# Reordering the start of attention in a decoder layer: gate weight split, last rotation, fourth pooling group

**Profile.** How to read it: one execution, slowest core, us unless ns; L and a number is a source line. 1 busy time by engine, 2 the same in 40 slices (tenths; PEclk the granted TensorE clock), 3 DMA queues, 4 the chain that set the end, 5 groups by cost and what they waited for, 6 DMA issues and landing times.

```text
span 2222.2 us, 34778 instructions
## 1 busy us (share of the span) xinstructions
PE 2105.7 (95%) x12281; PEld 1626.4 (73%) x12282; DVE 1507.1 (68%) x1565; ACT 1239.7 (56%) x1418; POOL 601.9 (27%) x586
## 2 busy tenths in 40 slices
PE   7989999989999769999999999999999999999993
PEld 5757888856888647777777777777777777777772
DVE  5554337456334648887767877677889877878873
ACT  4374235348223246776555665565777766767754
POOL 2260000326100323232222222222333343233231
PEclk9989999989999779999999999999999999999997
DMA  8202326320333189999888988888999998999975
GB/s 265 79 17 68 99 93 230 93 56 16 100 97 128 69 297 358 373 371 316 272 291 281 321 315 287 269 318 298 343 374 373 365 315 300 334 318 352 372 260 175
DMA packets 222069, 536.50 MB, mean 241 GB/s; under 512 B 19689, under 2 KB 100746, under 8 KB 221946
## 3 DMA queue, kind: packets, MB, share of 16 engines
q1 hardware_dynamic: 195514, 481.57, 60.3%
q0 software_dynamic: 24784, 52.25, 9.2%
q10 hardware_dynamic: 1712, 1.90, 0.4%
HBM read 495.43 MB, written 38.92 MB: 240 GB/s over the span
## 4 chain that ended last, share of the span: by engine, by line
PE 54%; issue 3%; DVE 3%; ACT 2%; DMA 2%; SPq 0%; ACTq 0%; DVEq 0%; POOLq 0%
PE banks L1730 28%; PE banks L1735 14%; PE banks L1748 7%; PE banks L1713 2%; DVE w_lo_e L1601 2%; ACT w_hi_e L1463 2%; PE banks L1741 1%; PE banks L1718 1%; PE banks L1753 1%; DVE a_lo L1612 1%; DVE raw_e L1698 0%; DMA raw_e<-in_w_up 0%; DMA x_rows<-y,entries 0%; DMA x_rows<-glu,entries 0%; DMA x_rows<-y_s,entries 0%
## 5 line engine op out<-in xcount | busy, mean ns | idle before, releaser
L1601 DVE TENSOR_TENSOR w_lo_e<-raw_e,w_hi_e 128x2048 fp32r<-128x2048 f32 x384 | 872.3, 2289 | 237.2 <-ACT w_hi_e L1463 237.0
L1463 ACT ACTIVATE w_hi_e<-raw_e 128x2048 fp32r<-128x2048 f32 x384 | 727.5, 1911 | 120.6 <-PE banks L1735 89.5
L1730 PE MATMUL banks<-w_hi_e,x_hi 128*128 128x512 f32 x1024 | 334.3, 408 | 2.8 <-ACT w_hi_e L1463 2.3
L1730 PE MATMUL banks<-w_hi_e,x_lo 128*128 128x512 f32 x1024 | 322.8, 396 | 0.0
L1735 PE MATMUL banks<-w_lo_e,x_hi 128*128 128x512 f32 x1024 | 282.1, 397 | 1.3
L491 DVE TENSOR_TENSOR w_lo_m<-raw_m,w_hi_m 128x2048 fp32r<-128x2048 f32 (+2 forms) x54 | 113.6, 2103 | 205.1 <-ACT w_hi_m L481 205.0
L1735 PEld LDWEIGHTS banks<-w_lo_e,x_hi 128*128 128x128 f32 x1024 | 192.3, 189 | 51.9 <-DVE w_lo_e L1601 8.3
L1730 PEld LDWEIGHTS banks<-w_hi_e,x_lo 128*128 128x128 f32 x1024 | 194.1, 190 | 45.4
L1730 PEld LDWEIGHTS banks<-w_hi_e,x_hi 128*128 128x128 f32 x1024 | 184.5, 190 | 49.7 <-ACT w_hi_e L1463 8.3
L764 PE MATMUL banks<-h_hi,w_hi_m 128*128 128x512 f32 x496 | 196.5, 396 | 5.6 <-DVE h_lo L1210 2.9
L765 PE MATMUL banks<-h_lo,w_hi_m 128*128 128x512 f32 x496 | 193.2, 390 | 0.0
(11 more groups left out here) (279 smaller groups left out, 3107.1 us busy)
## 6 DMA issues: line engine op xcount, KB each, us to landing
raw_e<-in_w_up SPq DMA_DIRECT2D x256, 1024.0 KB, 10.7
raw_e<-in_w_down SPq DMA_DIRECT2D x128, 1024.0 KB, 9.1
raw_m<-in_w_in SPq DMA_DIRECT2D x40, 512.0 KB, 5.3
raw_m<-in_w_in SPq DMA_DIRECT2D x10, 1024.0 KB, 7.2
raw_m<-in_w_attn_br SPq DMA_DIRECT2D x16, 512.0 KB, 4.0
raw_m<-in_w_out SPq DMA_DIRECT2D x8, 1024.0 KB, 5.0
xs<-in_x SPq DMA_DIRECT2D x12, 512.0 KB, 5.9
raw_m<-in_w_pool_br SPq DMA_DIRECT2D x16, 256.0 KB, 4.5
```

The lines of the kernel that those rows point to most:

```text
L1463: nc.scalar.activation(w_hi[:, h, :], raw[:, r, :], ACT.Copy).then_inc(hi_done, 1)
L1601: nc.vector.tensor_tensor(w_lo[:, h, :], raw[:, r, :], w_hi[:, h, :].bitcast(F32), ALU.subtract).then_inc(lo_done, 1)
L1730: nc.tensor.matmul(ps[:, bank + c, :], m[:, 2 * s + i, :], whi[:, i, 512 * c:512 * c + 512], start=s == 0 and i == 0 and which == 0, stop= ...
```

**Timings so far.**

| what | value |
|---|---|
| time, median of three runs (range) | 2224.76 us (2222.48 to 2227.43) |
| the profiled execution, its own time | 2223.91 us |
| its span | 2222.2 us |
| TensorE busy | 2105.7 us, 95% of the span |
| VectorE busy | 1507.1 us, 68% |
| ScalarE busy | 1239.7 us, 56% |
| GpSimd busy | 601.9 us, 27% |
| TensorE busy in 108 to 128 us, where attention of the first half begins | 11.93 us of 20.00, granted clock 0.66 |
| TensorE busy in 128 to 158 us, attention under way | 30.00 us of 30.00, granted clock 1.00 |

**Computes.**

```python
h = rmsnorm(x, norm1_g)
proj = einsum('bsd,de->bse', h, w_in) + b_in      # q | k | v | u_pool | g_attn | g_pool
q, k = partial_rope(q, positions), partial_rope(k, positions)
y_attn = sliding_window_gqa(q, k, v, attn_sinks) @ w_attn_br   # window 128, 16 heads, 2 kv heads, sinks
# pooling: per group g of 128 columns, window w in (2, 4, 8, 16)
#   pooled_g = (sum of the last w rows) / count - u_g ; mixed_g = pooled_g @ pool_w[g]
y_pool = multiscale_causal_pool(u_pool, pool_w, pool_scale) @ w_pool_br
merged = sigmoid(g_attn) * y_attn + sigmoid(g_pool) * y_pool
x = x + merged @ w_out
x = x + moe_ffn(rmsnorm(x, norm2_g), ...)         # 32 experts, top 4, clamped SwiGLU
out = rmsnorm(x, normf_g)
```

**Patch.** ScalarE and VectorE split slot `GATE0` one step earlier, right after the last q tile instead of after u3. ScalarE issues the transfers for the rotation of the last q tile one step earlier too. The reciprocal of unit 1 moves from behind the mask of unit 2 to just ahead of it. On GpSimd the fourth pooling group is cut in two: its window sums come ahead of the scaling of unit 1, the rest between the scalings of units 1 and 2. The instructions are the same in number and size.

```diff
 # ScalarE, loop over projection tiles ti
-                if ti == slot_last[s] and s + 2 < GATE0:
+                if ti == slot_last[s] and s + 2 <= GATE0:
                     hi_part(act, hf, s + 2)
...
                     for g in range(2 * unit, 2 + unit):
                         mixed_hi(hf, g)
-                    if unit:
-                        hi_part(act, hf, GATE0)
-                if ti - 1 in ROPED:
+                if ti - 1 in ROPED and ti < EARLY:
                     move_pairs(hf, ROPED.index(ti - 1))
+                if ti == EARLY - 1:
+                    move_pairs(hf, ROPED.index(ti))
 # GpSimd
-            pooling((0, 1, 2))
+            def window_sum(g):
+                w = POOL_WINDOWS[g]
+                src, n, i = u[:, g, :], 1, 0
+                while n < w:
+                    lo = 2 * n - 1
+                    st.link(nc.gpsimd.tensor_tensor(win[i % 2][:, lo:], src[:, lo:], src[:, lo - n:HIST + HALF - n], ALU.add))
+                    src, n, i = win[i % 2], 2 * n, i + 1
+                return src
+
+            def pooled_from(g, src):
+                st.link(nc.gpsimd.tensor_scalar(pooled[:, g, :], src[:, HIST:], 1.0 / POOL_WINDOWS[g], None, ALU.mult))
+                st.link(nc.gpsimd.tensor_tensor(pooled[:, g, 0:HIST], pooled[:, g, 0:HIST],
+                                                fix[:, bass.ds(hf, 1), HIST * g:HIST * g + HIST].rearrange("p a n -> p (a n)"), ALU.mult))
+                st.link(nc.gpsimd.tensor_tensor(pooled[:, g, :], pooled[:, g, :], u[:, g, HIST:], ALU.subtract))
+
+            def keep_history(g0, g1):
+                nc.gpsimd.tensor_copy(u[:, g0:g1, 0:HIST], u[:, g0:g1, HALF:HALF + HIST]).then_inc(hist_done, 1)
+
+            for g in range(3):
+                pooled_from(g, window_sum(g))
+            keep_history(0, 3)
             for m in range(UNITS):
-                if m == 2:
+                if m == 1:
                     pool.wait_ge(proj_evac, hf * NPE + U3_AT + 1)
-                    pooling((3,))
+                    sums = window_sum(3)
+                elif m == 2:
+                    pooled_from(3, sums)
+                    keep_history(3, 4)
 # VectorE, loop over projection tiles ti
                     mask_unit(hf, unit)
                     if unit:
-                        invert(hf, unit - 1)
+                        invert(hf, 0)
+                    else:
+                        lo_part(dve, hf, GATE0)
                     for g in range(2 * unit, 2 + unit):
                         mixed_lo(hf, g)
-                    if unit:
-                        lo_part(dve, hf, GATE0)
+                if ti == NPE - 1:
+                    invert(hf, 1)
...
             for n in range(2, UNITS + 4):
                 if n < UNITS:
                     mask_unit(hf, n)
-                if n <= UNITS:
+                if 3 <= n <= UNITS:
                     invert(hf, n - 1)
```

More of the change, by code:

```diff
@@ L1000, in _ @@
                     pool.wait_ge(x2_stored[t], 16)
[L1002 to L1017, removed]
```

**Estimate beforehand.** TensorE was taken to bound the kernel nearly everywhere except at attention's start, where it waits for GpSimd. Scaling unit 2 7.4 us sooner in each half summed to 14.8 us, nothing added for the clock: 2210 us, range 2205 to 2216.

**After the run.** The kernel needs nearly the same time, 0.32% less.

The changed kernel takes 2217.19 us (median of 7 runs, 2214.59 to 2220.70) against 2224.94 us before (7 runs): a ratio of 0.9968, 95% interval 0.9958 to 0.9978. That is 7.8 us faster, clear of noise, but only half of the 14.8 us that were forecast, and outside the forecast range.

The account below looks back on a forecast made before the run.

Parts of the forecast that it names:

- The forecast's opening reading: Whole kernel: TensorE bounds it nearly everywhere, except where attention begins, idling 5.41 and 5.06 us there for GpSimd's scaling of unit 2.
- What gains: GpSimd at attention's start: the window sums, about 4.7 us, move into its idle time of 7.75 us before unit 1's scaling.
- The early gate split ... leaves under 1 us of slack before the scores of unit 1, so nothing is added.: Before unit 1's scores: the split costs ScalarE about 2 us and VectorE 2.29 us during u3's product, adding nothing.
- The idle time of 7.75 us that the sums were to fill: GpSimd before unit 1's scaling: 7.75 us idle, to take the sums from about 104.5 to near 109.3.
- That is 7.4 us sooner ... Sum: 2 x 7.4: GpSimd scales unit 2 at 113.8 instead of 121.16; with the same wait in both halves, 14.8 us gained.
- the clock term: TensorE at unit 2's transposes: a shorter gap might keep the clock up, 1 to 2 us more per half; not expected.
- Unit 1's reciprocal ... should be ready by 108: VectorE: no longer behind the 2.29 us low part of the gate weights, so unit 1's scaling runs 109.3 to 110.4.
- sums of 4.7 us: GpSimd's window sums of the fourth pooling group: about 4.7 us, from about 104.5 to near 109.3.
- The rival that I named: Units 0 and 1: TensorE stalls before v's product, reciprocal slips 6 to 7 us; about 2225 or 2230 us; within 0.2%: 0.05.

**Why the prediction was right in its direction and wrong in its size.**

The change made the kernel 7.8 us faster (ratio 0.9968), where 14.8 us were forecast, 2210 us with a range of 2205 to 2216. The forecast's opening reading, that TensorE bounds the kernel nearly everywhere else, was too wide: before the change it was busy only 30.8 of 60 us in 740 to 800 us as well. The change doesn't touch that stretch.

- **What gains: right.** I said that the window sums of the fourth pooling group would leave the path of attention's unit 2. With the group put back in one piece and all else as changed, the kernel took 2223.27 us, within 0.2% of before. The cut is the source of the gain.
- **The step that failed: "The early gate split ... leaves under 1 us of slack before the scores of unit 1, so nothing is added."** I priced the early split of the gate weights by the time it takes on ScalarE and VectorE alone and put its effect on everything else at nothing. TensorE's work on the projections was indeed not held up. But the end of the split is also what sets a weight slot free, and so the 1 MB load of the next gate weights moved from 109.07 to 100.19 us of the first half, into the small transfers that swap the rotation pairs of the seventh q tile. VectorE waited 4.14 us for them; unit 1's mask and unit 0's reciprocal stand behind that rotation, and unit 0's scaling came at 109.46 in place of 103.27 us. Of these 6.2 us, 1.7 lay ahead of the change's first step, 1.2 came from ScalarE issuing the transfers later, behind its own part of the split, and 3.3 from the transfers landing late. The idle time of 7.75 us that the sums were to fill was no longer there.
- **This collision is the main cause of the missing gain, shown.** With that load alone held back until the transfers had landed, the kernel took 2211.97 us (ratio 0.9941), 5.2 us less than with the change as it is; the stretch from the last q tile's eviction to the first gate product then shrank by 7.1 and 7.4 us in the two halves, against 2.7 and 4.5 us with the change as it is and 7.4 forecast for each. With the last rotation's transfers put back in their old place instead, it stayed at 2217.54 us, so the small transfers' delay does not come from each other.
- **A second step that failed: "That is 7.4 us sooner ... Sum: 2 x 7.4".** I took the time by which GpSimd would scale unit 2 sooner as TensorE's gain. But TensorE waited for that scaling only 5.41 and 5.06 us, so without the clock that wait could give 10.5 us at most, and another wait took over: in the changed kernel no transposes wait for GpSimd, and TensorE waits 4.72 and 3.18 us for unit 2's maximum on VectorE, which stands behind the last rotation (1.44 and 2.09 before). TensorE in the two stretches from the last q tile's eviction to the first gate product, with the same 1145 matmuls in each kernel:

| kernel | idle, first and second half | idle, sum | busy, sum |
|---|---|---|---|
| before | 8.47 and 8.76 us | 17.2 us | 152.7 us |
| the change | 6.21 and 4.79 us | 11.0 us | 151.8 us |
| the change, load held back | 3.54 and 3.30 us | 6.8 us | 148.6 us |

- **With the load held back the time lies inside the forecast range (2211.97 us in 2205 to 2216), but in part by luck.** Of its 14.5 us in the two stretches 10.4 are idle time, about the most that the wait for GpSimd had to give. The other 4.1 us are the same matmuls in less busy time, which is the clock term, of which I said "I expect it still to fall" and which the sum put at nothing. In 108 to 128 us the granted clock was 0.66 before, 0.74 with the change and 0.91 with the load held back as well. In the second half of that last kernel four transposes took 0.66 us from unit 2 on, where before they did from unit 4 on.
- **A term mis-sized: "Unit 1's reciprocal ... should be ready by 108" and sums of 4.7 us.** The sums and the last rotation now run beside each other and both slow: rotation steps of 0.69 us took 1.33 to 1.64, the last three sums 4.19 in place of 3.54 (5.3 us with the first one, against the forecast 4.7), and the reciprocal came at 116.37, not before the sums' end at 115.8. With the load held back and that rotation all but left out, the same stretches shrank by a further 2.9 us in sum, 1.5 of them idle time of TensorE.
- **The rival that I named** had the earlier split delay the steps of units 0 and 1 so that unit 1's reciprocal slips by 6 to 7 us. Against the 108 us of the forecast it slipped by 8.4, of which 1.7 lay ahead of the change's first step: 6.6 us, the size that I had named. But it slipped by way of a DMA and the slowed last rotation and not of the stall that I described, and TensorE's projection of v was not held up. I gave this side too little: a range to 2220 would have been honest.

The collision agrees with the Trainium skill, "DMA: Bandwidth & Descriptors", section "Issuing engines are not separate DMA queues": transfers started from different engines run on the same 16 DMA engines and interleave. Here VectorE could use ScalarE's small ones 4.66 us after their last issue with SP's load beside them, and 1.36 us after it without. The same page's section on queues, rings and completion order says that a transfer's semaphore increment lands only after all earlier writes of its DMA engine, across queues. The packets of the last two small transfers themselves moved late here; whether the order of increments adds to that, no run here separates.

The mutual slowing agrees with the Trainium skill, "SBUF — State Buffer", section "Who interferes with whom": a VectorE instruction with two SBUF inputs contends with a GpSimd instruction that reads SBUF, and the ports that they share are an exclusive lock. The run with only 16 columns in the rotation shows a wait and not a share of bandwidth: its first and third step took 0.82 and 1.01 us though they had a thirty-second of the data. They ended at 109.79 and 110.93 us, 0.03 and 0.04 us behind the end of the add that GpSimd had in flight (109.76 and 110.89); the middle step, which fell around the gap between two adds (109.76 to 109.84), took 0.16 us.

**What to carry to other kernels.**

Moving a step earlier on a compute engine also moves whatever waits for its buffer: ask which load that step sets free, when it will now be issued, and which small transfers on the critical path are in flight then. One wait on the loading queue may keep the gain: here it was worth 5.2 us by the medians. A step that ends sooner on one engine gains, the clock aside, no more than the waits that it ends on the engine that bounds the kernel: here 5.41 and 5.06 us, and not 7.4 each. And idle time on GpSimd was not free for it while VectorE had two-operand work in the same microseconds: both paid, 4.19 in place of 3.54 us and 4.5 in place of 2.05.

**What the runs showed of the hardware.**

- A small on-chip transfer beside a 1 MB load was late or not by which of them came first. Of the four transfers of 16 KB (16 packets each, taken in the order of their issue) in the first half of the changed kernel, those issued at 99.08 and 99.74 us moved between 100.2 and 101.4 us, as quickly as before the change. Those issued at 100.40 and 101.06, behind the load's issue at 100.19, moved at 103.25 to 103.75 and 104.5 to 105.5 us, among the load's packets, and VectorE could go on at 106.35, as the load ended (DMA share 1.00 up to 106 us, 0.01 after). In the second half the first three had moved by 465.0, as the load's first packets came; the fourth, issued 0.13 us ahead of it (463.57 against 463.70), moved only at 466.0 to 466.6: so short a lead did not protect it.
- The slowing between VectorE and GpSimd goes by instruction and hardly by size: 0.64 to 0.95 us more on a step of 512 columns in the changed kernel (0.27 to 1.07 in others), 0.71 more on one of 2048, and 0.82 and 1.01 us in all on one of 16 columns, which ended with GpSimd's add. It can hit GpSimd as well: with the gate weights split late, one add of 513 columns took 3.20 us (1.27 undisturbed), up to 112.96, beside a low part that ended at 111.83 and a rotation step behind it.
- TensorE's full pace came back at different times for similar work. With the load held back four transposes took 1.02 us at unit 1, 0.82 at unit 2 and 0.66 at unit 3 in the first half, and 1.11, 0.66 and 0.66 in the second. What it did ahead was alike in both (an idle time of 1.7 to 1.9 us for a maximum and 1.2 us for v), so this is left open.
